# First two key tiles together, copies among the gathers, a late place of the ring

**Trace summary.** One profiled execution on the slowest core, in us unless ns is written; L12 is line 12 of the kernel. 1 busy time (PEld: TensorE's weight loads), 2 busy tenths in 40 slices (PEclk: granted clock), 3 DMA queues, 4 the chain that ended last, 5 costly groups with the idle time before them and its releaser, 6 DMA issues.

```text
span 528.4 us, 8137 instructions; the slowest of 8 cores (518.8 to 528.4 us)
## 1 busy us (share of the span) xinstructions
PE 506.2 (96%) x3078; PEld 375.8 (71%) x3078; DVE 333.5 (63%) x356; ACT 264.6 (50%) x231; POOL 132.4 (25%) x116
## 2 busy tenths in 40 slices
PE   5989999999999999999999999999999999997992
PEld 4978789979788797979789665664566456654582
DVE  1547743434736445464734878678879648876895
ACT  2446624232624434243441877476457657764660
POOL 0201865002514342011100746406472000000000
PEclk9889998999999999999999999999999999999897
DMA  7999969593959577797965899897869969999931
GB/s 130 278 300 306 340 198 339 188 292 151 327 211 350 176 289 154 216 298 238 245 224 195 255 320 339 290 354 248 272 230 301 351 240 308 327 336 326 355 130 42
DMA packets 24207, 138.31 MB, mean 262 GB/s; under 512 B 4110, under 2 KB 4254, under 8 KB 9890
## 3 DMA queue, kind: packets, MB, share of 16 engines
q1 hardware_dynamic: 19032, 124.09, 70.8%
q0 software_dynamic: 5136, 13.69, 9.4%
HBM read 136.56 MB, written 2.31 MB: 263 GB/s over the span
## 4 chain that ended last, share of the span: by engine, by line
PE 81%; DMA 8%; DVE 4%; DVEq 2%; SPq 2%; ACT 2%; issue 1%; ACTq 0%
PE bank L549 14%; PE bank L551 13%; PE bank L550 13%; PE bank L534 8%; PE bank L535 8%; PE bank L536 8%; DMA raw<-units 4%; DMA raw<-x_all 4%; PE bank L589 3%; SPq L399 2%; DVE raw_r L974 2%; PE bank L692 2%; PE bank L718 1%; PE bank L753 1%; ACT hi L821 1%
## 5 line engine op out<-in xcount | busy, mean ns | idle before, releaser
L974 DVE TENSOR_TENSOR raw_r<-raw,hi 128x2048 fp32r<-128x2048 f32 (+2 forms) x116 | 247.9, 2145 | 88.7 <-ACT hi L821 88.4
L821 ACT ACTIVATE hi<-raw 128x2048 fp32r<-128x2048 f32 (+2 forms) x116 | 207.9, 1798 | 93.2 <-DMA raw<-units 64.4
L534 PE MATMUL bank<-xall,hi 128*128 128x256 f32 (+1 forms) x384 | 112.1, 292 | 6.6 <-DVE raw_r L974 4.4
L535 PE MATMUL bank<-xall,hi 128*128 128x256 f32 (+1 forms) x384 | 110.6, 288 | 0.0
L536 PE MATMUL bank<-xall,raw_r 128*128 128x256 f32 (+1 forms) x384 | 110.5, 288 | 0.0
L549 PE MATMUL bank<-hi,xo 128*66 128x512 f32 (+2 forms) x272 | 105.0, 388 | 0.0
L550 PE MATMUL bank<-hi,xo 128*66 128x512 f32 (+2 forms) x272 | 103.8, 383 | 0.0
L551 PE MATMUL bank<-raw_r,xo 128*66 128x512 f32 (+2 forms) x272 | 103.7, 383 | 0.0
L534 PEld LDWEIGHTS bank<-xall,hi 128*128 128x128 f32 x384 | 74.9, 195 | 8.7 <-issue 7.9
L535 PEld LDWEIGHTS bank<-xall,hi 128*128 128x128 f32 x384 | 75.0, 195 | 0.4
L536 PEld LDWEIGHTS bank<-xall,raw_r 128*128 128x128 f32 x384 | 74.8, 195 | 0.0
(11 more groups left out here) (259 smaller groups left out, 570.5 us busy)
## 6 DMA issues: line engine op xcount, KB each, us to landing
raw<-units SPq DMA_DIRECT2D x110, 1024.0 KB, 9.6
raw<-x_all SPq DMA_DIRECT2D x8, 514.0 KB, 13.2
raw<-units SPq DMA_DIRECT2D x8, 256.0 KB, 17.7
raw<-units SPq DMA_DIRECT2D x2, 512.0 KB, 13.1
raw<-x_own SPq DMA_DIRECT2D x1, 640.0 KB, 22.3
xnat<-x_nat POOLq DMA_DIRECT2D x1, 528.0 KB, 8.8
gain_b<-ln POOLq DMA_DIRECT2D x1, 528.0 KB, 11.0
shift_b<-ln POOLq DMA_DIRECT2D x1, 528.0 KB, 10.4
```

The costliest lines, as they stand in the source:

```text
L534: pe.matmul(out, wh, xall[:, 0, k, cols], start=(k == 0), stop=False)
L535: pe.matmul(out, wh, xall[:, 1, k, cols], start=False, stop=False)
L821: act.activation(h, r, ACT.Copy).then_inc(hi_done, 1)
L974: dve.tensor_tensor(lo, r, h.bitcast(F32), ALU.subtract).then_inc(lo_done, 1)
```

**Timings so far.**

- time, median of 3: 527.58 us (526.94 to 527.72)
- profiled execution: 529.91 us, span 528.4 us on its slowest core
- spans of the cores: 518.8 to 528.4 us
- PE (TensorE) busy: 506.2 us, 96%
- DVE (VectorE), ACT (ScalarE), POOL (GpSimd) busy: 333.5, 264.6, 132.4 us
- DMA: 138.31 MB, 262 GB/s over the span
- chain that ended last: PE 81%, DMA 8%, DVE 4%

**Task.**

```python
def project(x, w_in, b_in):
    h = x @ w_in + b_in
    u, z_pool, q, kv, g_nsa, z_nsa, g_mrg = jnp.split(h, SPLIT_IDX, axis=-1)
    ...

def merge_out(x, y_pool, z_pool, o_nsa, z_nsa, g_mrg, w_up_pool, w_up_nsa, w_out, ln_g, ln_b):
    a = (y_pool * jax.nn.silu(z_pool)) @ w_up_pool
    b = (o_nsa * jax.nn.silu(z_nsa)) @ w_up_nsa
    h = (g_mrg[:, :, 0] * a + g_mrg[:, :, 1] * b) @ w_out
    return layer_norm(ALPHA * x + h, ln_g, ln_b)
```

**Change tried.**

1. The first two key tiles are loaded as pairs of quarters (512 KB, from a new input `pair` that holds both), and TensorE uses both on each piece of x before the next (`first_pair`). The second tile lies in one of the five raw places, no longer in a sixth (`raw10`), which the ring had until the fourth zn unit. Of the six pairs of matmuls on zeros within the first tile, two stay.
2. The memory of that sixth place holds a fourth high part until the same unit, and in this time the splits run three units ahead of TensorE, not two.
3. Two own units stand between the second and third key tile, not five; the three come later.
4. The ten copies of window rows are issued behind the last ten gathers of the second set of pages, no longer one by one behind later units.
5. A place joins the ring at the first unit of a, in memory that the probabilities leave (`raw11`).
6. The loads of the norm's gain and shift (66 x 2048 float32 each, 528 KB) are issued behind units out 7 and out 10, no longer b 3 and out 0.

```diff
@@ -62,14 +62,14 @@
 NCONST = 155 + 4 * OWN
 
 R, H = 5, 3
-R_LATE = 11
+R_LATE = 12
 LOOK, LOOK_LATE = 2, 3
 UNIT = 2048
 XUNIT = 4 * XA
 
 
 
-BETWEEN = (0, 5, 4, 4, 4, 4, 4, 3, 3, 3, 2, 0)
+BETWEEN = (0, 2, 5, 5, 4, 4, 4, 3, 3, 3, 3, 0)
 
 
 def unit_order():
...
@@ -98,10 +98,9 @@
 RAW_KINDS = ("w1", "pw")
 LAST_KV = SLOT[("kv", 11)]
 
-STREAM = [("x", 0), ORDER[0]] + [("x", g) for g in range(1, 4)] + [ORDER[1], ("xo", 0)] + ORDER[2:]
+STREAM = [("x", 0), ORDER[0], ORDER[1]] + [("x", g) for g in range(1, 4)] + [("xo", 0)] + ORDER[2:]
 PIECES = {("x", g): 2 for g in range(4)} | {ORDER[0]: 4, ORDER[1]: 4}
-FIRST = [(*("x", 0), 0)] + [p for g in range(4) for p in ((*ORDER[0], g), ("x", g, 1), ("x", g + 1, 0))][:-1] \
-    + [(*ORDER[1], i) for i in range(4)]
+FIRST = [p for g in range(4) for p in (("x", g, 0), (*ORDER[0], g), (*ORDER[1], g), ("x", g, 1))]
 AT = {u: n for n, u in enumerate(STREAM)}
 SPLIT = FIRST + [u for u in STREAM if u[0] not in RAW_KINDS and u not in PIECES]
 SPLIT_NO = {u: n for n, u in enumerate(SPLIT)}
...
@@ -130,13 +129,13 @@
 
 
 
-PLACE_ZN, PLACE_GB = 10, 9
-RAW = ring(STREAM, R, {PLACE_ZN: AT[ORDER[1]], PLACE_GB: AT[("w1", 3)] + 6, 5: AT[("kv", 11)] + 6, 6: AT[("kv", 11)] + 10, 7: AT[("gb", 15)] + 7, 8: AT[("a", 5)] + 9},
-           {PLACE_ZN: AT[("zn", 3)], PLACE_GB: AT[("gb", 3)]})
-HI = ring(W_UNITS, H, {3: W_NO[("kv", 11)] + 3})
+PLACE_ZN, PLACE_GB, PLACE_PT = 10, 9, 11
+RAW = ring(STREAM, R, {PLACE_GB: AT[("w1", 3)] + 6, 5: AT[("kv", 11)] + 6, 6: AT[("kv", 11)] + 10, 7: AT[("gb", 15)] + 7, 8: AT[("a", 5)] + 9, PLACE_PT: AT[("a", 0)]},
+           {PLACE_GB: AT[("gb", 3)]})
+HI = ring(W_UNITS, H, {3: W_NO[("kv", 11)] + 3, 4: 3}, {4: W_NO[("zn", 3)]})
 W_BEFORE = [sum(v in W_NO for v in ORDER[:n + 1]) for n in range(len(ORDER))]
 POST = LAST_KV + 1
-PACKED = [u for u in ORDER if u[0] != "gn" and u != ("fin", 4)]
+PACKED = [u for u in ORDER[2:] if u[0] != "gn" and u != ("fin", 4)]
 PACK_NO = {u: n for n, u in enumerate(PACKED)}
 
 
...
@@ -212,11 +212,13 @@
         _, raw8_r = overlay(("again_" + to_raw8[0], *to_raw8[1:]), ("raw8_r", [P, UNIT], F32R))
         xall = sb("xall", [P, 2, KD, XA], F32R)
 
-        prob, pT, gb, yo, pcT, mask = overlay(("prob", [P, 2, SEQ], F32), ("pT", [P, 2, SEQ], F32), ("gb", [P, 16, NR], F32),
-                                              ("yo", [P, 8, 2, NR], F32R), ("pcT", [PBLK, 4, P], F32), ("mask", [P, SEQ], F32))
-        _, raw9 = overlay(("to_gb", [P, 4 * SEQ], F32), ("raw9", [P, XUNIT], F32))
-        _, raw9_r = overlay(("to_gb2", [P, 4 * SEQ], F32), ("raw9_r", [P, XUNIT], F32R))
-        _, mask_r = overlay(("to_mask", [P, 4 * SEQ + 16 * NR + 16 * NR + 4 * P], F32), ("mask_r", [P, SEQ], F32R))
+        prob, pT, pcT, mask, gb, yo = overlay(("prob", [P, 2, SEQ], F32), ("pT", [P, 2, SEQ], F32), ("pcT", [PBLK, 4, P], F32),
+                                              ("mask", [P, SEQ], F32), ("gb", [P, 16, NR], F32), ("yo", [P, 8, 2, NR], F32R))
+        merged, raw11 = overlay(("merged", [P, 2, 4 * NR], F32), ("raw11", [P, XUNIT], F32))
+        _, raw11_r = overlay(("merged_again", [P, 2, 4 * NR], F32), ("raw11_r", [P, XUNIT], F32R))
+        _, raw9 = overlay(("to_gb", [P, 6 * SEQ], F32), ("raw9", [P, XUNIT], F32))
+        _, raw9_r = overlay(("to_gb2", [P, 6 * SEQ], F32), ("raw9_r", [P, XUNIT], F32R))
+        _, mask_r = overlay(("to_mask", [P, 5 * SEQ], F32), ("mask_r", [P, SEQ], F32R))
         ct = sb("ct", [P, GROUPS, CB, QB])
 
         oo, = overlay(("oo", [P, 8, 2, NR], F32R))
...
@@ -231,8 +233,7 @@
         raw7_r, = overlay(("raw7_r", [P, UNIT], F32R))
         xo = sb("xo", [P, KD, 2, NX], F32R)
         qT, zp = sb("qT", [P, NH, NR]), sb("zp", [P, 8, NR])
-        raw10, = overlay(("raw10", [P, XUNIT], F32))
-        raw10_r, = overlay(("raw10_r", [P, XUNIT], F32R))
+        hi4, = overlay(("hi4", [P, UNIT], F32R))
         zn, ga = sb("zn", [P, 8, NR]), sb("ga", [P, 16, NR])
         pcs8, pcg8, mk, sc32 = sb("pcs8", [8, NBLK]), sb("pcg8", [8, NBLK]), sb("mk", [8, NSEL]), sb("sc32", [8, NSEL])
         sb("rest10", [P, XUNIT - 24 * NR - 2 * NBLK - 2 * NSEL])
...
@@ -379,9 +381,20 @@
             size = size_of(u[0:2]) // n
             return whole[:, u[2] * size:(u[2] + 1) * size]
 
+        def fetch(eng, g):
+
+            halves = raw[:, RAW[("x", g)][0], :]
+            for i in range(2):
+                at = i * XUNIT // 2
+                eng.dma_start(halves[:, at:at + XUNIT // 2], x_all_d[2 * g + i]).then_inc(piece_in[("x", g, i)], 16)
+                if i == 0:
+                    s = RAW[ORDER[0]][0]
+                    eng.dma_start(raw[:, s:s + 2, g * CHUNK:(g + 1) * CHUNK], pair_d[g].rearrange("p (t c) -> p t c", t=2)
+                                  ).then_inc(piece_in[(*ORDER[0], g)], 16)
+
         def parts(u):
 
-            if u in piece_in:
+            if len(u) == 3:
                 whole = u[0:2]
                 if u[0] != "x":
                     return piece(raw_of(whole), u), piece(high_of(whole), u), piece(low_of(whole), u)
...
@@ -415,12 +430,10 @@
                     used(sp, ("gb", 15))
                 elif slot == 8:
                     sp.wait_ge(so_kept, 1)
+                elif slot == PLACE_PT:
+                    sp.wait_ge(o_ready, 4)
                 elif slot == PLACE_GB:
                     used(sp, ("w1", 3))
-                if u == ORDER[1]:
-                    for p in FIRST[-4:]:
-                        sp.dma_start(piece(raw_of(u), p), piece(source(u), p)).then_inc(piece_in[p], 16)
-                    continue
                 sp.dma_start(raw_of(u), source(u)).then_inc(raw_in[slot], 16)
             for c in range(4):
                 sp.wait_ge(y_rows, c // 2 + 1)
...
@@ -439,16 +452,21 @@
             pool.dma_start(state[:, :, :].rearrange("p c j -> p (c j)"), state_d).then_inc(const_in, 16)
             pool.dma_start(b_gn[:, :], b_gn_d).then_inc(const_in, 16)
 
-            def gather(n, dst, signal, pages=range(NPG), pace=None):
+            copies = [(src[1:512, :].rearrange("(a b) c -> a (b c)", b=7), dst.rearrange("(a b) c -> a (b c)", b=7),
+                       slice(at, min(at + 16, 73))) for src, dst in ((win_k_d, wink_o), (win_vn_d, winv_o)) for at in range(0, 73, 16)]
+
+            def gather(n, dst, signal, pages=range(NPG), pace=None, also=None):
                 for g in pages:
                     if pace is not None:
                         used(pool, pace(g))
                     pool.indirect_dma_start(dst(g), None, cache_d[n], bass.IndirectOffsetOnAxis(ap=idx[:, g:g + 1], axis=0)
                                             ).then_inc(signal, 16)
-
-            def cmp_pages(n, pace):
+                    if also is not None:
+                        also(g)
+
+            def cmp_pages(n, pace, also=None):
                 pool.dma_start(ct[:, GROUPS - 1, :, :].rearrange("p j n -> p (j n)"), pe_d[n]).then_inc(cmp_in, 16)
-                gather(n, lambda g: ct[:, 2 * g:2 * g + 2, :, :].rearrange("p h j n -> p (h j n)"), cmp_in, pace=pace)
+                gather(n, lambda g: ct[:, 2 * g:2 * g + 2, :, :].rearrange("p h j n -> p (h j n)"), cmp_in, pace=pace, also=also)
 
             def store(t):
 
...
@@ -467,16 +485,15 @@
             for t in range(4):
                 store(t)
             used(pool, ("w1", 1))
-            cmp_pages(1, lambda g: after(("w1", 1), 1 + g))
+            def copy(n):
+                src, dst, rows = copies[n]
+                pool.dma_start(dst[rows, :], src[rows, :]).then_inc(out_done, 16)
+
+            cmp_pages(1, lambda g: after(("w1", 1), 1 + g), lambda g: g >= 6 and copy(g - 6))
             for t in range(4, 8):
                 store(t)
             chunk_posted(pool, "u", 1)
             pool.dma_start(u_d, uT[:, :, HALO:NX]).then_inc(u_out, 16)
-            copies = [(src[1:512, :].rearrange("(a b) c -> a (b c)", b=7), dst.rearrange("(a b) c -> a (b c)", b=7),
-                       slice(at, min(at + 16, 73))) for src, dst in ((win_k_d, wink_o), (win_vn_d, winv_o)) for at in range(0, 73, 16)]
-            for n, (src, dst, rows) in enumerate(copies):
-                used(pool, after(("w1", 1), 18 + n))
-                pool.dma_start(dst[rows, :], src[rows, :]).then_inc(out_done, 16)
             pool.dma_start(st_o, state_n_d[1:HALO, :]).then_inc(out_done, 16)
             used(pool, ("w1", 3))
             pool.dma_start(mask[:, :], kpos_d.to_broadcast([P, SEQ])).then_inc(mask_in, 16)
...
@@ -497,7 +514,7 @@
 
             pool.wait_ge(so_kept, 1)
             pool.dma_start(xnat[0:NR, :], x_nat_d).then_inc(xnat_in, 16)
-            for n, (dst, u) in enumerate(((gain_b, ("b", 3)), (shift_b, ("out", 0)))):
+            for n, (dst, u) in enumerate(((gain_b, ("out", 7)), (shift_b, ("out", 10)))):
                 used(pool, u)
                 pool.dma_start(dst[0:NR, :], ln_d[n:n + 1, :].to_broadcast([NR, D])).then_inc(norm_in, 16)
 
...
@@ -535,6 +545,23 @@
```

(66 more changed lines are left out.)

**Forecast.** TensorE was taken to bound most of the kernel, with two stretches where it waits for data. From 527.6 us, 2 at the start and 3.5 at the end were subtracted: 522.1, predicted as 522.0 us, range 518.0 to 527.0.

**After the run.** New time over old: 1.0202, so slower.

| | before | after |
|---|---|---|
| time, median | 528.27 us (526.94 to 529.20, 6 runs) | 539.82 us (536.16 to 540.86, 6 runs) |
| ratio | | 1.0202, 95% interval 1.0172 to 1.0232 |
| profiled execution | 529.91 us, span 528.4 | 536.16 us, span 534.5 |

The kernel became 2% slower. The profiled execution after was the fastest of its six and the one before lay above its six, so the two traces hold 6.1 of the 11.5 us between the medians.

The account below looks back on a forecast made before the run.

Parts of the forecast that it names:

- two gains: Less TensorE waiting for data: about 2 us at the start and 3.5 us at the end of the kernel.
- the way to the other side: One raw place fewer makes own units late, about 0.8 us in each of ten groups, ending at 530 us; slower 0.13.
- The start: First key tiles: pair ends near 41.5 us, not 48.3; third key tile near 63.5, not 65.4; gain about 2 us.
- The last x piece: At the start, with both key tiles per x piece, the same 6.2 MB still land near 36 us.
- The copies: Copies among the gathers move where TensorE is not waiting: 0.
- The late stretch: At the end, the late place lets 1 MB more run ahead and two 528 KB loads leave: 3.5 us regained.

**Why the prediction was wrong.**

The prediction was 522.0 us, faster; the kernel went from 528.27 to 539.82 us, a ratio of 1.0202 (1.0172 to 1.0232).

**The main cause.** A raw place is a 1 MB buffer that a DMA fills with the weights of a unit; a split is the rounding on ScalarE and the subtraction on VectorE that make its high and low part. The change gave the memory of a sixth raw place to a fourth high part and let ScalarE and VectorE split weights three units ahead of TensorE instead of two. With that one part undone and all the rest of the change kept, the kernel took 519.52 us, 0.9813 of before (0.9791 to 0.9834). The part therefore cost about 3.9% of the time of before, some 20.5 us, and buried gains of about 10. With only the lookahead put back to two, five places kept, the ratio was 0.9986 (0.9959 to 1.0013): about 11.4 us were the lookahead, and the other 9 were the place, each to within about 2 us and undone in this order. Six places with three ahead were not tried, so what the lookahead costs where no place is short stays open.

**How the lookahead costs.** With five places, a split three ahead needs a place that TensorE has only just left, or is about to leave; and the units of w1, which need no split, are not counted in the three, so there the split reaches still further. At 108.57 us TensorE finished an own unit; at 108.65 the DMA of a unit five places further in the order went out into the place that this freed; ScalarE began to round it at 114.75, and VectorE's subtraction ran until 119.0. ScalarE and VectorE take their instructions in order, so the small copies of the gates that TensorE needed stood behind it, and TensorE idled for 3.7 us until 119.53. In all the trace gives TensorE 5.0 us of waits for copies of finished chunks and 3.7 for the copy of the gates; before these were 0.3 and 0. The three units with the longest of them took 15.2 us longer than before. With two ahead at the twelve places of the order around these units and three elsewhere, the ratio was 0.9991 (0.9950 to 1.0032), so nearly the whole price of the lookahead was there, as far as the interval tells. The Trainium skill, "TensorE: Matmul & The Clock Gate", section "Architectural detail", says that the queues of ScalarE and VectorE are strict FIFO; the trace agrees: a 0.57 us copy for a chunk that TensorE had finished at 92.88 us ran at 97.21, right behind a split that had waited 4.69 us for its data.

**How the missing place costs.** With five places and two ahead, TensorE still waited 6.4 us for key tiles; with six, 0.7. The DMA of the third key tile went out at 36.80 us with five places and at 29.84 with six, and the tile ended at 61.67 and 55.93 us. The Trainium skill, "Perfetto Trace Analysis", section "Optimization Strategy", takes a repeated gap on the engine that should be saturated as a sign that memory for the next tile may be short; the trace agrees: these waits of 6.4 us came in three key tiles and all but went with one place more. The low DMA share of the changed kernel (0.56 from 80 to 160 us, against 0.72 before) is no sign of the missing place alone: with five places and two ahead it was 0.73.

**The step that failed.** The sum had two gains and no cost. The move from two to three units ahead, which stood in the diff, was in no term and no rival; it cost about 11.4 us. And the sum put the lost raw place at nothing: it named it only as the way to the other side, own units that arrive late, 0.8 us in each of ten groups and 530 us in all. These 8 us are near the 9 that the place measured, but it was key tiles that arrived late, above all the third, and not an own unit in each group. The range ended at 527.0 us.

**The start: right direction, too small.** The prediction had the pair of key tiles end near 41.5 us and the third key tile near 63.5, for a gain of 2 us. They ended at 36.5 and 60.76 on the slowest core, a lead of 4.7 us. The last x piece was not near 36 us: its split on ScalarE began at 28.81. In the first 13 us the DMAs moved 228 GB/s, against 128 before; why they started so much better was not isolated. With the sixth place back the third key tile ended at 55.93 us, so the missing place took some 5 us of the start's gain. Start, order of the units and copies together, without the late parts and without the swap of memory, are worth 1.3% (0.9813 against 0.9940), about 6.7 us. This assumes that the parts add up. The copies, counted as 0, were not run alone.

**The late stretch: right.** The prediction counted 3.5 us for a late place in the ring and for two loads moved out of the busy stretch. These alone, in the kernel before, gave 0.9940 (0.9919 to 0.9961), 3.2 us. The TensorE wait of 2.8 us near 488 us, and the slower clock after it, were gone. Which of the two gave it was not separated.

**What to carry to other kernels.**

Lookahead is paid for in buffers: count how many units lie between the one that frees a buffer and the one whose work must wait for it, and compare the work in that distance with the time from the issue of the DMA to the end of the conversion. In the changed kernel a transfer took 4.8 to 7.4 us and the two conversions of a unit 4.2 on top, where an own unit gives TensorE 2.8 us of work. An engine that works in order turns a prefetch that is too early into a delay of whatever stands behind it, so ask of every deeper prefetch which small operation comes next on that engine and who needs it. When a change trades one kind of buffer for another, cost both sides before counting the gains of its other parts.

**What the runs showed of the hardware.**

A wait can cost more than its length. Windows of the kernel after around the second and the third long wait (us, busy of PE, PEld, DVE, ACT and POOL, granted clock, DMA share, GB/s):

```profile
95.70:97.90 2.20, 0.01 (x1) 0.00 (x1) 0.50 (x1) 2.08 (x2) 0.00 (x0) 0.50 1.02 376
97.90:105.00 7.10, 7.07 (x37) 6.96 (x37) 4.09 (x3) 1.98 (x2) 0.00 (x0) 0.68 0.28 117
...
111.20:115.80 4.60, 4.60 (x33) 4.36 (x31) 2.29 (x1) 3.11 (x3) 0.00 (x0) 1.00 0.78 305
115.80:119.50 3.70, 0.02 (x1) 0.00 (x0) 2.55 (x4) 0.95 (x2) 0.54 (x1) 1.00 0.87 332
119.50:126.00 6.50, 6.46 (x23) 4.38 (x24) 3.19 (x6) 2.32 (x3) 0.00 (x0) 0.50 0.09 37
126.00:137.00 11.00, 11.00 (x92) 11.00 (x92) 2.29 (x1) 1.69 (x1) 0.99 (x1) 0.98 0.31 109
```

In the last four lines TensorE idled for 3.7 us at a granted clock of 1.00 and then had 0.50 (1.2 of 2.4 GHz) for the next 6.5 us of work: of the 6.4 us by which that unit took longer than before, 3.7 are the wait and most of the rest is the clock.

The clock does not fall after waits alone. In the first two lines, around the first w1 unit, it stood at 0.50 from the start of the idle 2.2 us on, right after the gate unit with its 48 matmuls of 24 columns, and the 32 matmuls of w1 took 6.67 us; those of the second w1 unit took 4.62. In the kernel before, the clock fell after the same gate unit while TensorE was busy without a break:

```profile
82.00:85.00 3.00, 3.00 (x51) 3.00 (x50) 2.07 (x2) 2.39 (x2) 2.73 (x2) 1.00 0.95 262
...
86.00:89.00 3.00, 3.00 (x17) 3.00 (x16) 1.37 (x2) 0.00 (x0) 0.84 (x2) 0.51 0.99 385
```

There the key tile behind the gate unit took 13.39 us, where the key tile before that one took 11.75. With the sixth place back the first w1 unit took 6.31 us though no long wait stood before it. So about 2 of the 15.2 us, those that the first w1 unit ran slower, are not shown to come from the lookahead.

The Trainium skill, "TensorE: Matmul & The Clock Gate", section "What's actually happening", knows two levels of the clock, 1.2 and 2.4 GHz; the 0.50 and 1.00 in these windows agree.
